# Projecting two tiles with one load of the weights, and parking the second tile's results in DRAM

## The chip, the cores and the metric

The kernel runs on one core of a Trainium2 chip. Times are device microseconds (us) of one execution. The core has a tensor engine (PE), a vector engine (DVE), a scalar engine (ACT), a general engine that here issues the gathers (POOL), and a queue engine that issues most other transfers (SP). Sixteen DMA engines carry all transfers.

## The reference

A two-layer decoder step in float32, for a prompt of 512 tokens (four tiles of 128) and a batch of 8 sequences of 4 new tokens (one tile, padded to 16 rows for each sequence). Each layer is

```
h = rmsnorm(x, norm1_g) * (1 + sc1) + sh1
proj = h @ w_in                      # 1024 x 2824: q, k, v of the DeltaNet, z, b, a, q, k, v of the attention
o_dn = gated_delta(short_conv(proj...))        # carries a state from tile to tile
o_sw = sliding_window_attention(proj..., sinks)
x = x + g1 * (concat(o_dn, o_sw) @ w_out)
h2 = rmsnorm(x, norm2_g) * (1 + sc2) + sh2
x = x + g2 * peer(h2)                # per token: 8 heads x 16 best of 16384 experts, rows of two tables
```

and a last rmsnorm ends it. `peer` scores keys with `h2 @ wq` (1024 x 2048), takes the best 128 experts of a token, and needs 128 rows of 1024 floats from `peer_u` (for dot products with h2) and 128 from `peer_v` (summed with gelu of the dots as weights).

## The kernel before, in words

The work is cut into ten units: for each layer tiles 0 to 3 of the prompt and then the batch tile (unit number u = 5 x layer + tile). A unit is a head (norm, turning h, and the projection by six weight chunks: conv0, conv1, conv2, swq, z, misc), a body (DeltaNet and attention), and an end (wo0, wo1, the second norm, wq0 to wq3, the keys). The head of unit u + 1 is written out beside the tail of unit u, DVE's top-k search (`pairs`, `halves`, `weigh`).

The weights stream through `W`, which has two slots of 16 KB a partition. SP loads the chunks in order, each when the chunk two before it has been used (`freed`, a wait ahead of each load at L473). SP takes its instructions in order, so a wait in it holds all that stand behind it.

The experts are a second stream. A round is two experts of each token: two gathers of 128 rows x 4 KB from `peer_u`, two from `peer_v` (L593, L602, issued by POOL in order), two dot products on DVE (L1250), a gelu and two diagonal matrices on ACT (L813, L805), and sixteen accumulating matmuls on PE (L1552, L1554). `ubuf` and `vbuf` are rings of four rounds. There are 544 rounds, 64 for a prompt tile and 16 for a batch tile. Which round stands where in each engine's program is fixed by hand: the work of a unit is cut into seams (swq, z, misc, qkv, ..., keys, norm1, conv0, ..., hmisc), `DUE` says how many rounds are done by the end of a unit (8, then 52 for a unit, 48 for unit 5, then 64), and the table `SHARE` (of 64) spreads these over the seams. PE adds a round three steps after DVE's dots (`LAG`). Unit 0's own seams have no rounds but in its last stretch, beside head 1, where `FIRST_DUE` places eight.

The projection on PE is in `head` (L1307): the turned h goes to banks B0 and B1 (L1295), conv0 to conv2 and swq are 32 products of 128 x 128 x 128 for a chunk (L1320), z is L1327, misc L1332 and L1334. ACT normalises h on its way from PSUM to hT (L640) and copies results to `uT`, `swqT`, `z`, `kcat`, `kvtok` and `ab` (L633 to L669).

Of the kernel before, what the change touches and what calls it, by code (L numbers as in the profile page):

```python
# [15 lines left out]
F32 = mybir.dt.float32  # L16
# [5 lines left out]
P = 128  # L22
L = 2
# [43 lines left out]
    keys_sb=4, square_sb=4, root_sb=4, acc_ps=1, x_out=1)  # L67
# [12 lines left out]
assert sum(SHARE.values()) == PG  # L80
BATCH_SHARE = SHARE | dict(misc=1, qkv=1, qk=2, kk=1, sup0=1, sup1=1, sup2=1, sup3=1)
# [17 lines left out]

def chunks(u):  # L100
    return [c for c in CHUNKS if u % UNITS == TILES or c not in ("state", "cache")]
# [14 lines left out]
def due(u):  # L116
# [4 lines left out]
    share = BATCH_SHARE if u % UNITS == TILES else SHARE  # L121
# [9 lines left out]
def trunk(nc, ins, outs):  # L131
    with ExitStack() as ctx:
# [56 lines left out]
        pick = sb("pick", [P, 2, P])  # L189

# [28 lines left out]
        const_in, cst, sel_in = sem("const_in"), sem("cst"), sem("sel_in")  # L219
        layer_in, reset, p_stored = sem("layer_in"), sem("reset"), sem("p_stored")  # L220
        hist_in, turned_ps, turned_sb = sem("hist_in"), sem("turned_ps"), sem("turned_sb")
        fin_in, fin_sq, fin_root, fin_out, fin_stored = (sem("fin_" + n) for n in ("in", "square", "root", "out", "stored"))
        peer_order, fin_order = sem("peer_order"), sem("fin_order")
# [15 lines left out]
        mod_out = [sem(f"mod_out{i}") for i in range(2)]  # L239

# [50 lines left out]
        cT = hz[:, 0:KC * 32]  # L291

# [51 lines left out]
        def _(sp):  # L344
# [7 lines left out]
            sp.dma_start(sel[:], ins["sel"]).then_inc(sel_in, 16)  # L352
            sp.dma_start(pick[:, :, :], ins["pick"]).then_inc(sel_in, 16)
# [13 lines left out]
            def prompt_end(layer):  # L367
# [14 lines left out]
                sp.dma_start(hist, ins["hist"][layer]).then_inc(hist_in, 16)  # L382
# [20 lines left out]
            def keep_cache(u):  # L403
# [4 lines left out]
                for n, cache in enumerate(("k", "v")):  # L408
                    sp.dma_start(outs[cache + "_s"][layer, :, 0:P - 4, :],
                                 ins["cache_" + cache][layer, :, 4:P, :]).then_inc(cache_out, 16)  # L410
                    for b in range(NB):
# [6 lines left out]
                         wq0=("wq_ps", 1), wq1=("wq_ps", 2), wq2=("wq_ps", 3), wq3=("wq_ps", 4))  # L418
            last = [None, None]
            for u in range(DUES):  # L420
# [13 lines left out]
                elif tile == 0 or batch:  # L434
                    sp.dma_start(masks[:], ins["masks"][tile]).then_inc(masks_in, 16)
                elif tile == 1:
                    sp.dma_start(masks[:, 2 * P:3 * P], ins["masks"][tile, :, 2 * P:3 * P]).then_inc(masks_in, 16)
                for n, c in enumerate(chunks(u)):
# [4 lines left out]
                    if c == "conv1" and batch:  # L443
                        prompt_end(layer)
# [4 lines left out]
                    if c == "wq0":  # L449
# [4 lines left out]
                        settle()  # L454
                        for v in (G1, SH2, A2):
# [9 lines left out]
                    if c == "wq2":  # L465
                        wait("h2_sb", 1)
                        settle()
                        sp.dma_start(outs["xbuf"][layer + 1, tile], x[:]).then_inc(s["x_mid"], 16)
# [1224 lines left out]
```

## Time and profile before

| | |
|---|---|
| median of 3 runs | 3993.87 us (3986.56 to 4000.39) |
| the profiled execution's own time | 3996.28 us |
| its span, first to last instruction | 3994.4 us |
| granted PE clock, mean | 0.837 |
| moved by DMA | 1501.40 MB |
| read from HBM, written | 1477.56 MB, 22.35 MB |

The profile is of one execution. Busy times are unions, so an engine's share says how much of a stretch it had work under way; a matmul's recorded time overlaps the next one's. "DMA share" is the mean busy share of the 16 DMA engines. "issue" is time in which the engine waited for nothing that the profile shows.

In the rows below, units are found by PE's lines: a head lasts from the first turning of h (L1295) to the end of misc (L1334), a body from there to the first matmul of wo (L1514), and "wo-wq" from there to the next turning of h. Head 1 is 322.6 to 381.9 us, body 1 381.9 to 582.7, wo-wq 2 (unit 2's) 933.5 to 1012.3, head 3 1012.3 to 1081.3, body 3 1081.3 to 1286.1, head 6 2086.5 to 2172.1, wo-wq 7 2821.7 to 2910.5 and head 8 2910.5 to 2990.6.

### The profile page before, as it was taken

How to read it: one execution, taken by the hardware profiler on the slowest of the kernel's cores; microseconds unless marked ns; L12 is line 12 of the kernel's file. 1: busy time of each engine (PE TensorE's matmuls, PEld its weight loads, DVE VectorE, ACT ScalarE, POOL GpSimd, SP SyncE). 2: the span in 40 equal slices, each digit the busy share in tenths (PEclk: the TensorE clock that was granted, in tenths of full speed). 3: DMA queues.
4: the chain of work that ended last, by engine and by line, in shares of the span. 5: the costliest groups of instructions: out<-in, count | busy, mean ns of one | idle time of the engine just before them, and what ended most of it. 6: DMA issues, size and time to landing. Idle time of an engine off the chain costs nothing.

```text
span 3994.4 us, 52435 instructions
## 1 busy us (share of the span) xinstructions
PE 2931.9 (73%) x18620; PEld 1614.9 (40%) x18620; DVE 2663.2 (67%) x6296; ACT 1058.0 (26%) x2514; POOL 2351.9 (59%) x2248
## 2 busy tenths in 40 slices
PE   4777779679767777696697768766886687676756
PEld 3455237235423544372354325422552355243402
DVE  0338767865876787577667665876587658765764
ACT  0213322412332141224222322332223121412121
POOL 0104764775576467456754775577657764775565
PEclk7888889788878888797898889878987888787858
DMA  7958999999999999999999999999999999999998
GB/s 273 359 193 343 409 393 403 392 392 380 387 385 384 377 397 375 355 410 364 387 405 335 394 385 412 387 400 393 405 405 388 406 385 389 397 383 382 357 340 331
DMA packets 361218, 1501.40 MB, mean 376 GB/s; under 512 B 45391, under 2 KB 47823, under 8 KB 341725
## 3 DMA queue, kind: packets, MB, share of 16 engines
q0 software_dynamic: 321568, 1203.39, 77.7%
q1 hardware_dynamic: 37948, 289.41, 18.2%
q10 hardware_dynamic: 1440, 5.24, 0.3%
q8 instruction: 148, 2.42, 0.2%
q14 instruction: 114, 0.93, 0.1%
HBM read 1477.56 MB, written 22.35 MB: 376 GB/s over the span
## 4 chain that ended last, share of the span: by engine, by line
DVE 28%; PE 27%; DMA 22%; issue 10%; POOL 8%; ACT 4%; SPq 1%; DVEq 0%; POOLq 0%; ACTq 0%
DMA vbuf<-in_peer_v,idxs 11%; DVE ubuf L1250 9%; DMA ubuf<-in_peer_u,idxs 7%; PE ACC L1552 6%; POOL ubuf L593 4%; POOL vbuf L602 4%; PE B L1514 4%; PE B L1530 4%; PE B L1320 2%; DMA W<-in_w_big 1%; PE B L1295 1%; PE ACC L1558 1%; DVE J L1102 1%; PE B L1327 1%; DVE J L1135 1%
## 5 line engine op out<-in xcount | busy, mean ns | idle before, releaser
L593 POOL DMA_INDIRECT ubuf<-in_peer_u,idxs x1088 | 1175.3, 1080 | 872.7 <-issue 352.3
L1552 PE MATMUL ACC<-vbuf,diag 64*64 64x512 f32 x4096 | 1242.3, 720 | 590.9 <-DMA vbuf<-in_peer_v,idxs 459.0
L602 POOL DMA_INDIRECT vbuf<-in_peer_v,idxs x1088 | 1141.2, 1049 | 510.6 <-issue 326.3
L1250 DVE CUSTOM_DVE_ANT_0 ubuf<-ubuf,h2p 128x1024 f32<-128x1024 f32 x960 | 1144.7, 1222 | 192.5 <-DMA ubuf<-in_peer_u,idxs 191.5
L1554 PE MATMUL ACC<-vbuf,diag 64*64 64x512 f32 x4096 | 1242.2, 721 | 0.0
L1552 PEld LDWEIGHTS ACC<-vbuf,diag 64*64 64x64 f32 x4096 | 278.9, 152 | 1304.5 <-issue 559.0
L805 ACT ACTIVATE diag<-ident,a 128x128 f32<-128x128 f32 x1024 | 355.3, 395 | 1103.7 <-DVE a L1205 1033.2
L813 ACT ACTIVATE a<-a 128x2 f32<-128x2 f32 x544 | 110.3, 203 | 845.5 <-DVE a L1250 836.8
L1320 PE MATMUL B<-hT,W 128*128 128x128 f32 x2560 | 308.9, 284 | 21.4 <-DMA W<-in_w_big 17.1
L1320 PEld LDWEIGHTS B<-hT,W 128*128 128x128 f32 x2560 | 302.0, 199 | 54.5 <-issue 28.4
L1530 PEld LDWEIGHTS B<-hT,W 128*128 128x128 f32 x2560 | 293.6, 194 | 33.1 <-issue 28.9
L1530 PE MATMUL B<-hT,W 128*128 128x128 f32 x2560 | 300.9, 279 | 0.7 <-issue 0.7
L1554 PEld LDWEIGHTS ACC<-vbuf,diag 64*64 64x64 f32 x4096 | 274.0, 152 | 0.0
L1205 DVE TENSOR_TENSOR a<-a,gates 128x2 f32<-128x2 f32 x544 | 86.2, 159 | 183.5 <-ACT a L813 179.5
L1250 DVE CUSTOM_DVE_ANT_0 ubuf<-ubuf,hz 128x1024 f32<-128x1024 f32 x128 | 153.6, 1223 | 44.0 <-DMA ubuf<-in_peer_u,idxs 43.6
L1558 PE MATMUL ACC<-vbuf,diag 128*128 128x512 f32 x256 | 127.5, 646 | 50.0 <-DMA vbuf<-in_peer_v,idxs 26.8
L1514 PE MATMUL B<-W,hT 128*128 128x512 f32 x320 | 144.2, 610 | 1.6 <-ACT hT L766 1.6
L995 DVE TENSOR_TENSOR uT<-uT,B 128x512 f32<-128x512 f32 x50 | 34.4, 688 | 160.6 <-PE B L1394 160.6
L1097 DVE MAX8 v<-J 128x8 f32<-128x128 f32 x160 | 35.0, 280 | 144.6 <-ACT J L784 144.3
L813 ACT ACT_TABLE_LOAD x96 | 123.2, 1283 | 1.7
L543 POOL DMA_DIRECT2D ubuf<-in_w_ada x16 | 8.8, 548 | 170.3 <-PE ACC L1279 169.4
L1558 PEld LDWEIGHTS ACC<-vbuf,diag 128*128 128x128 f32 x256 | 50.4, 206 | 125.8 <-issue 103.5
(274 smaller groups left out, 3637.4 us busy)
## 6 DMA issues: line engine op xcount, KB each, us to landing
W<-in_w_big SPq DMA_DIRECT2D x110, 2048.0 KB, 10.9
ubuf<-in_w_ada POOLq DMA_DIRECT2D x16, 2048.0 KB, 11.6
ubuf<-in_peer_u,idxs POOLq DMA_INDIRECT x1088
vbuf<-in_peer_v,idxs POOLq DMA_INDIRECT x1088
vbuf<-in_w_ada POOLq DMA_DIRECT2D x8, 2048.0 KB, 13.1
W<-in_w_misc SPq DMA_DIRECT2D x10, 1056.0 KB, 8.3
dram_xbuf<-x SPq DMA_DIRECT2D x10, 512.0 KB, 7.1
xp<-dram_xbuf POOLq DMA_DIRECT2D x10, 512.0 KB, 6.9
```

What stands on the lines that cost most here:

```text
L593: g.indirect_dma_start(out=ubuf[:, i % R, e % G, :], out_offset=None, in_=ins["peer_u"], in_offset=off).then_inc(u_in[e % SLOTS_UV], 16)
L602: g.indirect_dma_start(out=vbuf[:, v // G % R, v % G, :], out_offset=None, in_=ins["peer_v"], in_offset=off).then_inc(v_in[v % SLOTS_UV], 16)
L805: last = A.activation(diag[:, i % R, j, :], pick[:], ACT.Copy, scale=a4[:, i % R, 2, j:j + 1])
L813: A.activation(a4[:, i % R, 1, :], a4[:, i % R, 0, :], ACT.Gelu).then_inc(gelu_sb, 1)
L1205: V.tensor_tensor(a4[:, i % R, 2, :], a4[:, i % R, 1, :], gates[:, u % 2, G * k:G * k + G], ALU.mult).then_inc(ag_sb, 1)
L1250: last = V.tensor_tensor_reduce(row, row, h2s[u], 1.0, 0.0, ALU.mult, ALU.add, a4[:, i % R, 0, j:j + 1])
L1320: last = T.matmul(B[2 + i][:, P * j:P * j + P], blocks(u, c)[:, j, k, :], hT[:, k, :], start=(k == 0), stop=(k == KC - 1))
L1514: last = T.matmul(B[i][:], hT[:, k, :], cols(u, f"wo{i}")[:, k, :], start=(k == 0), stop=(k == KC - 1))
L1530: last = T.matmul(B[(4, 5, 0, 1)[i]][:, P * j:P * j + P], blocks(u, f"wq{i}")[:, j, k, :], hT[:, k, :], start=(k == 0), stop=(k == KC - 1))
L1552: T.matmul(ACC[0][rows, :], diag[rows, i % R, j, rows], vbuf[rows, i % R, j, 0:512], start=first, stop=done, skip_group_check=True)
L1554: last = T.matmul(ACC[1][other, :], diag[rows, i % R, j, rows], vbuf[rows, i % R, j, 512:1024], start=first, stop=done, skip_group_check=True)
L1558: last = T.matmul(ACC[c][:], diag[:, i % R, j, :], vbuf[:, i % R, j, 512 * c:512 * c + 512], start=first, stop=done, skip_group_check=True)
```

## The change

In each layer, tiles 1 and 3 (units 1, 3, 6, 8, `PAIRED`) also project the tile that follows them (units 2, 4, 7, 9, `LIGHT`). A paired head loads the next tile's x into `h` once its own h has been turned (`next_x`), normalises it on DVE, turns it on PE into a new buffer `nextT`, and multiplies each of the six weight chunks with it right after, or ahead of, the unit's own products. ACT copies the six results, one by one, into the two halves of `h` (`staged`), and SP stores each to a DRAM buffer `park`. Ahead of its load of wq2 the paired unit's SP then loads the six pieces from `park` to where the next unit wants them (`unpark`). The light unit doesn't load the six chunks; its PE and ACT only raise the semaphores that others wait for, its DVE skips the first norm. The batch unit is light, so its state chunk is the first that it loads, and `prompt_end` moves ahead of it. A slot of `W` is freed by the second use of a chunk (`park_ps`). Two new tables, `PAIR_SHARE` and `LIGHT_SHARE`, spread the rounds over the seams ahead of and in a paired and a light head. Some semaphores are merged (`const_in`, `spare_square`, `park_in`).

```diff
@@ tables @@
+PAIR_SHARE = SHARE | dict(swq=1, qk=2, rhs=1, scores=2, softmax=2, wo=2,
+                          norm1=2, conv0=2, conv1=2, conv2=4, hswq=3, hz=2, hmisc=2)
+LIGHT_SHARE = SHARE | dict(swq=1, scores=2, softmax=2, wo=2,
+                           norm1=2, conv0=2, conv1=2, conv2=2, hswq=3, hz=2, hmisc=2)
+PROJECTED = ["conv0", "conv1", "conv2", "swq", "z", "misc"]
+PAIRED = [l * UNITS + t for l in range(L) for t in (1, 3)]
+LIGHT = [u + 1 for u in PAIRED]
+PIECES = [512, 512, 512, 512, 512, MISC + P]
 def chunks(u):
-    return [c for c in CHUNKS if u % UNITS == TILES or c not in ("state", "cache")]
+    return [c for c in CHUNKS if (u % UNITS == TILES or c not in ("state", "cache"))
+            and not (u in LIGHT and c in PROJECTED)]
-    share = BATCH_SHARE if u % UNITS == TILES else SHARE
+    share = BATCH_SHARE if u % UNITS == TILES else PAIR_SHARE if u + 1 in PAIRED else LIGHT_SHARE if u + 1 in LIGHT else SHARE
@@ SP @@
+            def next_x(u):
+                layer, tile, _ = place(u + 1)
+                waiter(sp, u)("hT_ps", 2)
+                settle()
...
+                sp.dma_start(h[:], outs["xbuf"][layer, tile] if layer else ins["xs"][tile]).then_inc(next_in, 16)
+            def park(u, i):
+                sp.wait_ge(park_sb, len(PIECES) * PAIRED.index(u) + i + 1)
+                settle()
+                sp.dma_start(parked(i), staged(i)).then_inc(park_out[i % 2], 16)
+            def unpark(u):
...
+                for dst, src in ((uT[:, :, HIST:HIST + P], outs["park"][:, 0:AT_PIECE[3]].rearrange("p (c t) -> p c t", c=CH)),
+                                 (swqT[:, :, :], parked(3).rearrange("p (j n) -> p j n", j=4)),
+                                 (z[:], parked(4)),
+                                 (kvtok[:, 1, :], outs["park"][:, lo:lo + 2 * P]),
+                                 (ab, outs["park"][:, lo + 2 * P:lo + MISC]),
+                                 (kcat[:, 1, :], outs["park"][:, lo + MISC:lo + MISC + P])):
+                    sp.dma_start(dst, src).then_inc(park_in, 16)
@@ SP, in the loop over chunks @@
                         sp.dma_start(outs["xbuf"][layer + 1, tile], x[:]).then_inc(s["x_mid"], 16)
+                        if u in PAIRED:
+                            unpark(u)
...
+                        elif last[at][0] in PAIRED and last[at][1] in PROJECTED:
+                            sp.wait_ge(park_ps, len(PIECES) * PAIRED.index(last[at][0]) + PROJECTED.index(last[at][1]) + 1)
...
                     sp.dma_start(dst, src).then_inc(w_in[c], 16)
+                    if u in PAIRED and c == "conv1":
+                        next_x(u)
+                    if u in PAIRED and 2 <= n < 2 + len(PIECES):
+                        park(u, n - 2)
@@ ACT @@
+                def stage(i):
...
+                    act.wait_ge(park_ps, len(PIECES) * pair + i + 1)
+                    act.wait_ge(park_out[i % 2], 48 * pair + 16 * (i // 2))
+                    src = B[(0, 1, 0, 1, 3, 2)[i]][:, 0:PIECES[i]]
...
+                    last.then_inc(park_sb, 1)
@@ PE, head @@
+                if u in LIGHT:
+                    for i in range(4):
+                        waiter(pe, u - 1)("keys_sb", i + 1)
+                    for name in ("hT_ps", "conv_ps", "swq_ps", "z_ps", "misc_ps"):
+                        pe.sem_inc(s[name], PER_UNIT[name])
+                    yield from HEAD
+                    return
...
+                    if shared and c == "conv1":
+                        pe.wait_ge(next_normed, PAIRED.index(u) + 1)
+                        for n in range(2):
+                            for j in range(4):
+                                k = 4 * n + j
+                                last = T.transpose(B[n][:, P * j:P * j + P], h[:, P * k:P * k + P], ident[:])
+                            last.then_inc(nextT_ps, 1)
+                    if shared and c == "conv2":
+                        pe.wait_ge(nextT_sb, 2 * PAIRED.index(u) + 2)
+                        blocks4("conv0", B[0], nextT).then_inc(park_ps, 1)
+                        blocks4("conv1", B[1], nextT).then_inc(park_ps, 1)
+                    if shared and c == "swq":
+                        pe.wait_ge(park_sb, at + 1)
+                        blocks4("conv2", B[0], nextT).then_inc(park_ps, 1)
                     chunk(u, c)
...
+                    blocks4(c, B[2 + i], hT).then_inc(s["conv_ps" if i < 3 else "swq_ps"], 1)
+                    if shared and c == "swq":
+                        pe.wait_ge(park_sb, at + 2)
+                        blocks4("swq", B[1], nextT).then_inc(park_ps, 1)
                     yield HEAD[1 + i]
                 chunk(u, "z")
+                if shared:
+                    pe.wait_ge(park_sb, at + 3)
+                gate_cols(B[0], hT).then_inc(s["z_ps"], 1)
+                if shared:
+                    wait("uT_sb", 1)
+                    gate_cols(B[3], nextT).then_inc(park_ps, 1)
                 yield "hz"
                 chunk(u, "misc")
+                if shared:
+                    pe.wait_ge(park_sb, at + 4)
+                misc_cols(B[1], hT).then_inc(s["misc_ps"], 1)
+                if shared:
+                    misc_cols(B[2], nextT).then_inc(park_ps, 1)
                 yield "hmisc"
```

## Rows read from the trace of the kernel before

**Rows 1.** The page's head: busy engines, DMA share in 40 slices, two queues.
```profile
span 3994.4 us, 52435 instructions
PE 2931.9 (73%) x18620; PEld 1614.9 (40%) x18620; DVE 2663.2 (67%) x6296; ACT 1058.0 (26%) x2514; POOL 2351.9 (59%) x2248
DMA  7958999999999999999999999999999999999998
...
q0 software_dynamic: 321568, 1203.39, 77.7%
q1 hardware_dynamic: 37948, 289.41, 18.2%
```
**Rows 2.** Busy time in stretches: head 1, body 1, wo-wq 2, heads 3 and 6.
```profile
core 0: us, PE busy (x) PEld busy (x) DVE busy (x) ACT busy (x) POOL busy (x), PEclk, DMA share, GB/s
322.60:381.90 59.30, 54.13 (x380) 42.96 (x383) 54.13 (x173) 22.29 (x43) 21.28 (x21) 0.92 0.83 331
381.90:582.70 200.80, 137.37 (x859) 59.35 (x858) 142.97 (x263) 64.50 (x156) 152.89 (x145) 0.79 1.01 398
...
933.50:1012.30 78.80, 71.43 (x481) 46.15 (x480) 43.72 (x154) 18.31 (x44) 40.15 (x39) 0.93 0.99 394
1012.30:1081.30 69.00, 63.45 (x444) 43.73 (x448) 62.28 (x184) 16.45 (x41) 27.31 (x29) 0.91 0.98 384
...
2086.50:2172.10 85.60, 67.96 (x409) 47.83 (x410) 65.15 (x188) 16.44 (x40) 28.64 (x30) 0.86 0.90 346
```
**Rows 3.** Waits of POOL in head 3: who, for whom, us, times, longest.
```profile
POOL ubuf L593 <- DVE a L1250: 19.1, 3, 10.4
POOL ubuf L593 <- PE ACC L1554: 15.6, 2, 8.0
```
**Rows 4.** Waits in body 1 for gathered rows.
```profile
PE ACC L1552 <- DMA vbuf<-in_peer_v,idxs: 40.9, 31, 5.3
...
DVE ubuf L1250 <- DMA ubuf<-in_peer_u,idxs: 13.8, 11, 2.5
```
**Rows 5.** The line that loads the weight chunks, L484: issue to landing.
```profile
DMA to landing us min/median/max: 5.0/10.7/29.9
```
**Rows 6.** Busy time in stretches: PE at its fullest, DMA's dearest and fastest.
```profile
600.00:700.00 100.00, 93.37 (x782) 71.27 (x782) 76.71 (x253) 23.70 (x59) 47.76 (x48) 0.95 1.00 403
1350.00:1400.00 50.00, 28.95 (x204) 19.08 (x197) 43.09 (x132) 8.47 (x20) 19.86 (x20) 0.76 1.01 342
2600.00:2650.00 50.00, 35.14 (x190) 12.02 (x186) 37.13 (x74) 20.45 (x47) 39.34 (x36) 0.74 1.03 409
```
**Rows 7.** PE's groups in head 3: busy us, mean ns | idle before.
```profile
L1320 PE MATMUL B<-hT,W 128*128 128x128 f32 x256 | 29.8, 277 | 0.0
L1552 PE MATMUL ACC<-vbuf,diag 64*64 64x512 f32 x66 | 19.6, 716 | 4.9 <-ACT diag L805 4.9
...
L1327 PE MATMUL B<-W,hT 128*128 128x512 f32 x16 | 7.1, 599 | 0.6 <-DMA W<-in_w_big 0.6
L1332 PE MATMUL B<-W,hT 128*128 128x264 f32 x16 | 4.4, 435 | 0.0
L1295 PE MATMUL B<-ident,h 128*128 128x128 f32 x8 | 2.0, 428 | 7.4 <-DVE h L879 7.4
L1334 PE MATMUL B<-hT,W 128*128 128x128 f32 x16 | 1.9, 275 | 0.0
```
**Rows 8.** Waits for gathered rows in wo-wq 7 and in head 8.
```profile
DVE ubuf L1250 <- DMA ubuf<-in_peer_u,idxs: 14.9, 11, 2.7
...
PE ACC L1552 <- DMA vbuf<-in_peer_v,idxs: 11.4, 5, 6.5
```
**Rows 9.** PE's projection group in head 1.
```profile
L1320 PE MATMUL B<-hT,W 128*128 128x128 f32 x256 | 32.0, 290 | 4.5 <-DMA W<-in_w_big 2.4 <-ACT hT L640 2.1
```
**Rows 10.** DVE's dot products in head 3.
```profile
L1250 DVE CUSTOM_DVE_ANT_0 ubuf<-ubuf,h2p 128x1024 f32<-128x1024 f32 x16 | 18.9, 1220 | 0.0
```
**Rows 11.** ACT: copies of one bank (ns min/median/max), and head 3's normalising columns.
```profile
L633 ACT COPY uT<-B x30: 568/570/590, 78.7 to 3368.8; 128x512 f32<-128x512 f32 x30
...
L640 ACT ACTIVATE hT<-B,modT 128x128 f32<-128x128 f32 x8 | 2.9, 468 | 2.2 <-PE B L1295 2.2
```

More of the change, by code:

```diff
@@ L633, in channels, with normed @@
                     return A.copy(uT[:, 4 * i:4 * i + 4, HIST:HIST + P], four(B[2 + i]))
[L635 to L642 removed]
+                def normed(dst, ps_done, sb_done):
+                    for i in range(2):
+                        ps_done(i)
+                        for k in range(4 * i, 4 * i + 4):
+                            last = A.activation(dst[:, k, :], four(B[i])[:, k - 4 * i, :], ACT.Identity,
+                                                bias=modT[:, layer, k, 0:1], scale=modT[:, layer, KC + k, 0:1])
+                        last.then_inc(sb_done, 1)
@@ new lines, in head @@
+                if u in LIGHT:
+                    act.sem_inc(s["root_sb"], 1)
+                    act.sem_inc(s["hT_sb"], 2)
+                    yield from ("norm1", "conv0", "conv1")
+                    hists = layer + int(batch)
+                    act.wait_ge(park_in, 16 * (PARK_IN * (LIGHT.index(u) + 1) + hists))
+                    act.sem_inc(s["swq_sb"], 1)
+                    act.sem_inc(s["z_sb"], 1)
+                    if batch:
+                        src = uT[:, :, HIST:HIST + P].rearrange("p c (b t) -> p c b t", b=NB)
+                        A.copy(src[:, :, :, 0:HIST], hist).then_inc(s["uT_sb"], 1)
+                        A.copy(tails, src[:, :, :, HIST + 1:HIST + 4]).then_inc(tails_sb, 1)
+                    else:
+                        act.sem_inc(s["uT_sb"], 1)
+                    act.sem_inc(s["misc_sb"], 1)
+                    yield from ("conv2", "hswq", "hz", "hmisc")
+                    return
@@ L643, in head @@
+                root(u, 1, ss)
+                normed(hT, lambda i: wait("hT_ps", i + 1), s["hT_sb"])
                 yield "norm1"
+                if u in PAIRED:
+                    pair = PAIRED.index(u)
+                    act.wait_ge(spare_square, pair + 1)
+                    A.activation(ss, ss, ACT.Sqrt).then_inc(spare_root, 1)
                 channels(0)
                 yield "conv0"
+                if u in PAIRED and not place(u + 1)[2]:
+                    normed(nextT, lambda i: act.wait_ge(nextT_ps, 2 * pair + i + 1), nextT_sb)
```

171 lines of the change are left out of this document (114 added, 57 removed).

## The prediction

> **What bounds the kernel now.** I read the page's head first [rows 1]: PE is busy 73% of the span, DVE 67%, but the line of DMA shares stands at nine tenths or more from the fifth of 40 slices to the last but one. The gathers on q0 fill 77.7% of the 16 engines' time and the loads on q1, mostly weight chunks, 18.2%; all queues together leave some 3.5% of 3994.4 us, or 140 us, idle. Then I cut the span by PE's stages: head (the input projection), body, and wo to wq [rows 2]. In layer 0 the share is 1.01 in body 1, 0.99 and 0.98 in the stretch wo-wq 2 and in head 3. Only the start (head 1: 0.83) and head 6 (0.90) have room. So fewer bytes are worth time, one for one, as long as nothing else makes the DMA engines idle.
>
> What else could is seen in the same rows. In head 3 PE is busy 63.45 of 69.0 us and DVE 62.28: both are as full as the DMA. The waits of POOL, which issues the gathers, say who leads there: 19.1 us for DVE's dot products and 15.6 us for PE's additions [rows 3], that is, it waited for buffers to come free. In body 1 it is the reverse: PE waited 40.9 us and DVE 13.8 us for gathered rows [rows 4]. Heads are set by the engines, bodies by transfers, and the chunks fill the DMA engines in the heads. The change takes transfers out of four heads and puts PE work into four others.
>
> **The transfers.** Each of the four light units drops five chunks of 2048 KB and one of 1056 KB. A chunk's shortest time from issue to landing is 5.0 us [rows 5], so a light unit saves 5 x 5.0 + 2.6 (by bytes) = 27.6 us, all four 110 us; at q1's mean (18.2% of 3994.4 us for 289.41 MB, 2.51 us/MB) it would be 116. Added are, four times, a tile of x (0.52 MB) and 128 x 2952 floats written and read again (1.51 MB each way): 14.2 MB. No row has such pieces, down to 512 bytes a line, by themselves. From below 2.51 us/MB gives 36 us; from above the dearest stretch I found, 1.01 of 50 us at 342 GB/s or 2.95 us/MB [rows 6], gives 42. I take 39. Net: **-71 us** (-68 to -80).
>
> One window moved 409 GB/s [rows 6], and it is the engines' time per byte that is used up. The Trainium skill ("DMA: Bandwidth & Descriptors", Specifications) puts a core's HBM limit at about 358 GB/s; by that page the 32 MB saved net would be an estimated 90 us, and the forecast 19 us lower. The measured rate is above that limit, so the row decides.
>
> **PE in the paired heads (units 1, 3, 6, 8).** Head 3 shows the pieces [rows 7]: four chunks 29.8 us, z 7.1, misc 4.4 + 1.9, turning h 2.0, and the additions of 66/8 = 8.25 rounds 19.6, or 2.4 us a round. The second tile repeats all but the additions. Its misc (6.3 us) comes after the first tile's misc and lies beside body's DVE start, so 29.8 + 7.1 + 2.0 = 39 us are on PE's path. PAIR_SHARE also gives the seams from norm1 to hz 15 rounds in 64 instead of 10: times 52/64 that is 4.1 more, 9.7 us. So head 3 goes from 69 to 69 + 39 + 9.7 = 118 us. It was taken at a granted clock of 0.91; a stretch with PE busy 93.37 of 100 us had 0.95 [rows 6], and 118 x 0.91 / 0.95 is 113. I take 113.
>
> What can DMA do meanwhile? A round is four gathers of 0.524 MB; at q0's mean (77.7% of 3994.4 us for 1203.39 MB, 2.58 us/MB) 5.4 us. 12.3 rounds are 67, the head's six chunks 27.6, x and parking about 5: 100 us. So the DMA engines would be out of work for 13 us, less what the ring takes. It holds four rounds, 16 gathers. With POOL already waiting in that head for DVE more than for PE [rows 3], u's half is mostly full and v's has room: I allow five gathers, 7 us (0 to 22). Left: 6 us, in head 3 and in head 6 (whose DMA share is 0.90 already), so +12 (0 to 36). In head 8 PE still waits 11.4 us for v rows and in the stretch ahead of it DVE 14.9 us for u rows [rows 8]; with 64 rounds to the unit DMA is well behind there, so 0 (0 to 7).
>
> **The start.** Head 1 takes 59.3 us at a DMA share of 0.83 [rows 2], and FIRST_DUE keeps its eight rounds. Its end moves by 32.0 (its own four chunks [rows 9]) + 7.1 + 2.0 = 41 us, 40 at the better clock. Body 1 waits for gathers (40.9 and 13.8 us, above), so what the ring fetches meanwhile comes back: I allow 12 us of the four rounds' 22 (0 to 20). Start: **+28** (20 to 41).
>
> **Rounds moved out of the bodies.** PAIR_SHARE and LIGHT_SHARE take rounds out of swq, scores, softmax and wo, where the chain runs through DVE. DVE saves some 2.7 us a round there (two dots of 1220 ns [rows 10] and their small companions), DMA loses 5.4 us of work: 2.7 us of idle for a moved round, unless the ring holds it. Three seams x 0.81 x 2.7 = 6.6 us a body; I take 2 in each of four bodies of shorter units, **+8** (0 to 26). The light heads are covered: their DVE work (62.28 us in head 3, two or three more rounds of 2.7) comes to about 69 us, DMA's (11 rounds and wo0, wo1) to about 70, and PE has none of its 43 us of projection.
>
> **What is added to queues.** ACT copies six pieces at 570 to 590 ns and eight columns at 468 ns [rows 11], 6.5 us a paired head where it is busy 16.45 of 69 [rows 2]: hidden, by PE's longer head; if that cover went, 6.5 us x 4 at most. DVE's extra norm, 1.2 + 0.75 us and a square root by ACT, is hidden the same way. The light heads lose the same amounts. On SP every park waits for ACT, and behind it stand the next weight chunk and later the mod rows and keys; the six loads of parked pieces stand ahead of wq2. conv2 can only be loaded when conv0 has been used twice, one chunk (7.5 us) before it is wanted, against a median of 10.7 us to landing [rows 5]: bounds 0 and 3.5 us a head. Since DMA has room in just that stretch I take 0, the 5.0 us end. The batch units' state and hist come earlier: between 0 and -9.
>
> **The sum.** -71 + 12 + 28 + 8 = -23. The profiled execution took 3996.3 us (span 3994.4, 1.9 around it), 2.4 over the median of 3993.9. From 3996.3 that is 3973; laid on the median, **3971 us**, 0.6% faster.
>
> **Rivals.** (a) The ring and the better clock cover all of it: heads and bodies cost nothing and the start 20, so -71 + 20 = -51, 3943. For it: each term above has 0 as its end. The Trainium skill ("Trainium Kernel Development and Optimization", Best Practices) would have TensorE judged by weight-load time and not by matmul busy time. By that page head 3, with 43.73 us of loads in 69.0 [rows 2], has 25 us of room. Against: the four chunks ran in 29.8 us with no idle time before them [rows 7], so a second pass can't be fitted between them.
> (b) PE becomes the bound and the trade loses. The place is the four paired heads, where PE is busy over 90% before any of it. At 118 us and with a ring that is full on entry each of heads 3 and 6 leaves DMA idle for 18 us, head 8 for 7, the start costs 41 and the bodies 26: -71 + 36 + 7 + 41 + 26 = +39, 4033. It turns slower once the idle time added passes 71 us. For it: POOL's waits [rows 3]. Against: layer 1's heads wait for DMA [rows 8].
> (c) SP is late with weights: conv2 by 3.5 us and wq2, behind the six loads (4.6 us of transfers by the price above), by 4.6, four times each: +32 on the forecast, about 4003. For it: PE waited 2.4 us for chunks in head 1 though they were asked for earlier [rows 9]. Against: wq2 must wait for wq0's use anyway.
>
> **How the numbers follow.** Forecast 0.40 (3955 to 3990), (a) 0.20, (c) 0.15, (b) 0.25. A measurement of this kernel can't tell less than 0.3%, 12 us, from no change, so 3982 and 4006 are the bounds. Faster: (a) 0.20 and three quarters of the forecast, 0.50. Same: the rest of the forecast, most of (c), a little of (b): 0.24. Slower: 0.26. The range leaves out a tenth at either end: 3938 to 4030.
>
> **What would show it.** In the profile after: 1469 MB moved, 32 less than before; light heads of about 70 us with PE under half busy; head 3 of 105 to 120 us with a DMA share of 0.9 to 1.0 (below 0.85 is rival (b), 1.0 rival (a)); head 1 near 97 us and body 1 with shorter waits for gathers; PE waits on W chunks under 5 us a head (more is rival (c)). The forecast is wrong if the idle DMA time of the paired heads adds up to more than 30 us, or if bodies 2 and 5 fall below a share of 0.95.

## The result

The changed kernel takes 4149.55 us (median of 4, 4143.43 to 4166.32) against 3997.13 us: a ratio of 1.0377 [1.0348, 1.0405], 3.8% slower. The forecast was 3971 us, 0.6% faster, so it has the wrong sign and misses by 179 us; even rival (b), which allowed most for a loss, was 117 us short. The profiled execution took 4146.45 us, 150 us more than that of before.

The page's head of the changed kernel, to be read against [rows 1]:

```profile
span 4144.6 us, 52527 instructions
...
PE 2964.5 (72%) x18620; PEld 1629.7 (39%) x18620; DVE 2661.0 (64%) x6296; ACT 1038.3 (25%) x2492; POOL 2351.7 (57%) x2248
...
DMA  7957998899889999999998999899999999999998
...
q0 software_dynamic: 321568, 1203.39, 76.6%
q1 hardware_dynamic: 47612, 257.34, 16.0%
```

It moves 32 MB less, as meant, PE has the same number of matmuls, and the line of DMA shares still stands at eight or nine tenths. By the reading of the prediction such a kernel ought to be shorter. The stretches, in the cut of [rows 2] (head 1, body 1, heads 3, 6 and 8; columns as there):

```profile
317.10:421.20 104.10, 97.41 (x692) 82.11 (x696) 62.65 (x187) 28.28 (x60) 30.12 (x31) 0.94 0.72 273
421.20:601.60 180.40, 123.58 (x810) 58.53 (x810) 128.44 (x239) 60.37 (x144) 131.45 (x124) 0.80 0.98 375
1037.60:1156.40 118.80, 111.56 (x820) 84.41 (x824) 76.92 (x213) 25.91 (x64) 51.80 (x51) 0.96 0.86 329
2152.90:2283.90 131.00, 116.59 (x777) 88.20 (x778) 75.15 (x208) 27.80 (x68) 48.58 (x49) 0.92 0.81 299
3002.20:3132.10 129.90, 117.61 (x868) 85.31 (x870) 84.46 (x228) 28.50 (x72) 64.72 (x63) 0.96 0.95 371
```

Head 1 went from 59.3 to 104.1 us, head 3 from 69.0 to 118.8, head 6 from 85.6 to 131.0, each with PE busy for nine tenths of it. Body 1 went from 200.8 to 180.4, with fewer gathers in it (124 instructions on POOL for 145).

Light heads have no projection on PE, so for sums over all units I cut the span once more: a head from the last keys matmul of the unit before to DVE's first step with the misc columns, a body from there to the first wo matmul, wo-wq from there to the last keys matmul. In this cut light head 2 is, before and after:

```profile
649.30:732.20 82.90, 69.00 (x489) 44.71 (x488) 73.35 (x224) 23.48 (x54) 37.95 (x38) 0.90 1.00 397
```
```profile
683.70:769.10 85.40, 37.79 (x201) 9.48 (x200) 77.60 (x222) 14.92 (x42) 45.27 (x45) 0.67 0.83 297
```

PE's work fell from 69.0 to 37.8 us and the chunks are gone, yet the stretch is 2.5 us longer: DVE is busy 77.6 of 85.4 us. (The prediction's 70 us for a light head are meant in the first cut, in which head 2 took 68.2 us before, from 658.6 to 726.8.)

Sums over the stages, in us, from the profiles of all kernels (differences to before; E1 to E14 are the experiments below):

| | paired heads 1, 3, 6, 8 | light heads 2, 4, 7, 9 | bodies 1 to 9 | wo-wq 1, 3, 6, 8 | the rest | span |
|---|---|---|---|---|---|---|
| before | 349 | 362 | 1980 | 300 | 1003 | 3994.4 |
| after | +198 | +5 | -70 | +33 | -15 | +150 |
| E1 light loads short | -2 | -13 | +4 | -13 | -2 | -27 |
| E2 PE twice | +112 | +1 | +9 | -5 | +5 | +122 |
| E3 light PE short | -1 | -9 | +7 | +12 | +6 | +15 |
| E4 both short | -1 | -15 | +5 | -11 | -2 | -25 |
| E5 pieces after wq | +198 | +31 | -61 | -21 | -7 | +139 |
| E6 old shares | +159 | -45 | +9 | +42 | +1 | +166 |
| E7 second pass short | +125 | +2 | -65 | +30 | -14 | +77 |
| E8 all loads short | -6 | -12 | -4 | -21 | -16 | -59 |
| E9 half rows | -6 | -14 | -2 | -20 | -26 | -68 |
| E10 pieces after wq2 | +196 | +3 | -54 | +33 | -14 | +164 |
| E11 light top-k short | +202 | -35 | -71 | +39 | -13 | +122 |
| E12 rounds to heads | +45 | +66 | -44 | -17 | -5 | +44 |
| E13 every other v | -5 | -12 | -176 | -17 | -34 | -244 |
| E14 no v | -6 | -14 | -239 | -16 | -51 | -326 |

One execution of the same kernel differs from another by up to some 40 us (before by 3986.56 to 4024.94; E3's profiled one was the longest of its ten), and E2 and E3 show 5 to 12 us in columns that their edits don't touch. So single columns are read to about 10 us, and totals by the ratios below. The columns of a row are parts of the span and add up to it by construction.

### The profile page after: what moved, and what is told of

It reads as the page before. It is cut to its first block, busy times and chain, and to the rows that moved or that the text cites. A ratio compares the mean times of both kernels' runs of the same rounds, so it can differ in the third digit from the quotient of the medians.

```text
span 4144.6 us, 52527 instructions
## 1 busy us (share of the span) xinstructions
PE 2964.5 (72%) x18620; PEld 1629.7 (39%) x18620; DVE 2661.0 (64%) x6296; ACT 1038.3 (25%) x2492; POOL 2351.7 (57%) x2248
## 3 DMA queue, kind: packets, MB, share of 16 engines
q0 software_dynamic: 321568, 1203.39, 76.6%
## 4 chain that ended last, share of the span: by engine, by line
DVE 30%; PE 29%; DMA 18%; issue 10%; POOL 7%; ACT 4%; SPq 2%; DVEq 0%; POOLq 0%; ACTq 0%
DVE ubuf L1391 10%; DMA vbuf<-in_peer_v,idxs 7%; PE ACC L1741 6%; POOL ubuf L678 4%; DMA ubuf<-in_peer_u,idxs 4%; PE B L1719 4%; PE B L1454 4%; PE B L1703 3%; POOL vbuf L687 3%; DMA W<-in_w_big 3%; PE B L1461 2%; PE B L1436 1%; DVE J L1243 1%; DVE J L1276 1%; DVE J L1280 1%
## 5 line engine op out<-in xcount | busy, mean ns | idle before, releaser
L1741 PE MATMUL ACC<-vbuf,diag 64*64 64x512 f32 x4096 | 1281.6, 743 | 650.3 <-DMA vbuf<-in_peer_v,idxs 407.7
L1743 PE MATMUL ACC<-vbuf,diag 64*64 64x512 f32 x4096 | 1281.3, 744 | 0.0
L1741 PEld LDWEIGHTS ACC<-vbuf,diag 64*64 64x64 f32 x4096 | 290.1, 157 | 1420.6 <-issue 649.9
L1719 PE MATMUL B<-hT,W 128*128 128x128 f32 x2560 | 304.4, 282 | 55.3 <-DMA W<-in_w_big 54.5
L1719 PEld LDWEIGHTS B<-hT,W 128*128 128x128 f32 x2560 | 297.7, 197 | 84.6 <-DMA W<-in_w_big 61.7
L1743 PEld LDWEIGHTS ACC<-vbuf,diag 64*64 64x64 f32 x4096 | 284.8, 157 | 0.0
L1454 PE MATMUL B<-hT,W 128*128 128x128 f32 x1536 | 181.5, 281 | 16.3 <-DMA W<-in_w_big 12.0
L1454 PEld LDWEIGHTS B<-hT,W 128*128 128x128 f32 x1536 | 178.1, 196 | 24.5 <-DMA W<-in_w_big 13.0
L1454 PE MATMUL B<-nextT,W 128*128 128x128 f32 x1024 | 123.4, 285 | 12.5 <-ACT nextT L725 7.9
L1454 PEld LDWEIGHTS B<-nextT,W 128*128 128x128 f32 x1024 | 121.6, 201 | 19.8 <-ACT nextT L725 9.5
```

The source lines that it names most:

```text
L1454: last = T.matmul(bank[:, P * j:P * j + P], blocks(u, c)[:, j, k, :], src[:, k, :], start=(k == 0), stop=(k == KC - 1))
L1719: last = T.matmul(B[(4, 5, 0, 1)[i]][:, P * j:P * j + P], blocks(u, f"wq{i}")[:, j, k, :], hT[:, k, :], start=(k == 0), stop=(k == KC - 1))
L1741: T.matmul(ACC[0][rows, :], diag[rows, i % R, j, rows], vbuf[rows, i % R, j, 0:512], start=first, stop=done, skip_group_check=True)
L1743: last = T.matmul(ACC[1][other, :], diag[rows, i % R, j, rows], vbuf[rows, i % R, j, 512:1024], start=first, stop=done, skip_group_check=True)
```

## The experiments

The theory that stood behind the forecast: the DMA engines' time is the bound, so what the transfers lose is won. The rival: PE and DVE set the heads, and the share of about 1.0 only keeps them company.

**Does less to load give time? (E1, E3, E4, E8; all on the kernel before.)**

E1 shortens the six chunks of the light units, E3 their matmuls, E4 both:

```diff
+                    if u in LIGHT and c in PROJECTED:          # E1, E4
+                        dst, src = dst[:, 0:128], src[:, 0:128]
...
+                ks = 1 if u in LIGHT else KC                   # E3, E4
-                        for k in range(KC):
+                        for k in range(ks):
```

> The kernel before, in which units 2, 4, 7 and 9 load only the first 128 of the 4096 (2112) columns of each of their six projection chunks; all waits and all matmuls stay, so these units' projections are made of what the slot held before, and their results differ. It takes 45 MB of transfers away and nothing else. Theory 'transfers' (my prediction: the DMA engines set the pace, their time is worth time one for one): 5 x 4.8 + 2.5 = 26 us a unit, about -105 us, 3890. Theory 'engines' (the heads are set by PE and DVE, freed DMA time is not time): -30 to 0 us, with the four light heads within 3 us of those before.

> The kernel before, in which the heads of units 2, 4, 7 and 9 do only the first of the eight products that each output block sums (their projections are partial); loads and waits stay. It takes some 38 us of PE work out of each of the four light heads. Theory 'engines': DVE, busy 0.84 to 0.88 there, sets the head next, so a head gains what DVE sat idle, 5 to 12 us: -20 to -50 in all. Theory 'transfers': the bytes are the same, so 0 to -10.

> The kernel before with both cuts in units 2, 4, 7 and 9: short loads and one product in eight. It is all that the change gives, without any of its costs. Theory 'transfers': -105 to -115. Theory 'engines': the light heads are DVE's, 8 to 14 us shorter each, with what the next bodies gain -35 to -70; PE's 38 us in each of the light heads are then of no use, while the same 38 us cost their full length in the paired heads.

E1: 3971.36 us, 0.993 [0.9899, 0.9961], 29 us under before. E3: 3996.39 us, 0.9993 [0.9977, 1.0009]. E4: 3968.28 us, 0.9913 [0.9884, 0.9941], 33 us under. E1 takes nearly the whole of the removed transfers away and adds nothing; the prediction gave that 110 us, and it is worth 29. E3's expectation by the engines missed too: PE relief alone is worth nothing in the run. In these heads DVE is at least as full as PE (73.35 and 69.00 of 82.9 us in light head 2, above). In the profiled execution they gain 9 us, and wo-wq 1 and 3 take 6 and 5 us more, with PE busy all through at a granted clock of 0.91 for 1.00. E8 goes all the way and shortens every weight chunk from unit 1 on:

```diff
+                    if u and (c in BIG or c == "misc"):
+                        dst, src = dst[:, 0:128], src[:, 0:128]
```

> The kernel before, in which all units but the first load only the first 128 columns of every weight chunk (projection, wo, wq): some 190 MB less, 450 us of all DMA engines' time at the price that rows of before give; matmuls and waits stay, results differ. Theory 'transfers': the DMA engines set the time of the kernel, so -300 us or more until something else bounds. Theory 'engines': only what the engines wait for gathered rows and chunks can go, and the chain through DVE and PE stays: -60 to -160 us, DMA share about 0.85 to 0.9.

3943.64 us, 0.988 [0.9857, 0.9902]: 210 MB less on q1 (289.41 to 79.14) and 49 us won. Body 1 and head 2 of E8, in the second cut:

```profile
381.20:585.20 204.00, 134.78 (x834) 60.37 (x834) 141.10 (x261) 63.60 (x151) 155.43 (x143) 0.80 0.98 373
651.90:734.60 82.70, 67.11 (x488) 44.52 (x488) 73.37 (x224) 23.36 (x54) 37.72 (x38) 0.92 0.69 237
```

Head 2 has a DMA share of 0.69 for 1.00 and the same length, 82.7 us for 82.9. It wasn't waiting for transfers, and all eight heads of the first two columns lose only 19 of their 711 us. In body 1 the share stays at 0.98, with almost nothing but gathers; what sets the bodies is asked further below.

**What does the second pass cost by itself? (E2 on before, E7 on after.)**

```diff
+                passes = 2 if u in PAIRED else 1               # E2
...
+                    for _ in range(passes):
                         for j in range(4):
                             for k in range(KC):
...
-                        for k in range(KC):                    # E7
+                        for k in range(1 if src is nextT else KC):
```

> The kernel before, in which the heads of units 1, 3, 6 and 8 run each chunk's matmuls twice into the same bank; results are the same, nothing else is added. It is the PE half of the change by itself. Theory 'transfers': the ring of four rounds takes up a part, as in the prediction: the start 28 to 40 us, the other three heads 6 to 18 us each, in all +45 to +95. Theory 'engines': each head grows by the whole second pass, 44 us of PE, so +150 to +180, 4145 to 4175, with the paired heads 40 to 48 us longer.

> The changed kernel in which the products with the second tile sum only the first of eight (the light units' projections are partial); norm, turning, copies, parking and loading stay. Theory 'engines': the second pass costs here what it costs by itself, 113 us in the kernel before with every pass run twice, so 4150 - 100 = about 4050, 30 to 60 us over the kernel before: what is left is the parking, the queue and the waits less the 35 us that the light units give. Rival: the parking itself is dear, and less than 70 us come back.

E2: 4117.77 us, 1.0283 [1.0263, 1.0303], 117 us over before, between what the two theories said. It is all in the paired heads (+36, +32, +21 and +22 us). Head 3 before and in E2, second cut:

```profile
1003.00:1086.70 83.70, 69.16 (x489) 45.14 (x488) 73.33 (x224) 23.48 (x54) 38.15 (x38) 0.90 0.98 385
```
```profile
1029.30:1145.50 116.20, 108.38 (x809) 81.76 (x808) 73.29 (x222) 23.26 (x54) 41.13 (x41) 0.96 0.84 315
```

PE's busy time rose by 39 us and the stretch by 32.5, at a DMA share of 0.84: in layer 0 little covers the pass. In layer 1 about half of it is covered; there PE had idle time in the head, 17.6 of 85.6 us in head 6 [rows 2]. The bodies don't get it back (+9). That also refutes rival (a), whose room beside the weight loads would have hidden all of it. E7: 4072.88 us, 1.0196 [1.0174, 1.0218]. Without seven eighths of the second pass the changed kernel wins 77 us, between the 100 expected and the 70 of the rival, and still loses 80: the pass is about half of the loss.

**Moving rounds, and the parked pieces. (E6, E5, E10; all on after.)**

```diff
-    share = BATCH_SHARE if u % UNITS == TILES else PAIR_SHARE if u + 1 in PAIRED else LIGHT_SHARE if u + 1 in LIGHT else SHARE
+    share = BATCH_SHARE if u % UNITS == TILES else SHARE       # E6
```

> The changed kernel with the table SHARE of before for all prompt units, so that no rounds are moved from the bodies to the heads. Theory 'engines': a round costs PE 2.4 us in a paired head and DVE 2.7 us in a light head or a body's DVE-bound seams, so moving it is worth next to nothing: -15 to +15 us, with paired heads 10 to 15 us shorter, light heads 5 to 8 us shorter and bodies 10 to 15 us longer each. Theory 'transfers': the paired heads then have less for the DMA engines to do, 4 rounds x 5.4 us, and the whole is 20 to 60 us slower.

4173.45 us, 1.0452 [1.0431, 1.0473]. The moved rounds help: without them the kernel is 0.7% or 24 us slower still, which the expectation gave to the transfers' theory (20 to 60). The table shows another way. The rounds take 79 us out of the bodies and put 39 into the paired heads and 50 into the light ones, 10 more than they take; what they win lies in wo-wq (9) and the other stretches (17), and no run says why. The prediction had them as a loss of 8.

E5 queues the loads of the parked pieces on SP behind wq3, E10 right behind wq2:

```diff
-                        if u in PAIRED:
-                            unpark(u)                          # was ahead of wq2
...
+                if u in PAIRED:
+                    unpark(u)                                  # E5: after the loop over chunks
...
+                    if u in PAIRED and c == "wq2":
+                        unpark(u)                              # E10
```

> The changed kernel with the six loads of parked pieces issued after the unit's last chunk (wq3) and not ahead of wq2. Theory 'queue' (the stretch wo-wq of the paired units grew by 15.5, 10.7, 1.3 and 5.6 us since wq2 waits behind the six loads): all of that comes back, -25 to -35 us, and PE's waits for W chunks in those stretches (13.7 and 8.9 us in units 1 and 3) fall below 3 us. Rival: the stretches grew since the paired heads left the rings and ACT behind; then less than 10 us come back.

> The changed kernel, but the six loads of the parked pieces of a paired unit are queued on SP right behind wq2 instead of ahead of it. If the 33 us that the four stretches from wo to wq gained come from wq2 standing behind those six loads, these stretches go back to within 3 us of the kernel before (as they did with the loads behind the whole of wq, where the light heads lost 8 to 10 us since the pieces then came late), and the light heads now stay where they are in the changed kernel: the run is 25 to 35 us under the changed kernel, near 4118. If any delay of the loads costs the light heads, some 4127 as in that run. If wq was late for another reason, no difference.

E5: 4126.88 us, 1.0325 [1.0303, 1.0348], 0.5% or 23 us under after (25 to 35 expected). Its wo-wq stretches are those of before or shorter (-21 in the sum for +33), and the light heads pay for the late pieces (+31 for +5). E10: 4162.15 us, 1.043 [1.0397, 1.0464], not the 4118 expected: its wo-wq sum is after's. The rows of wo-wq 1 say why. In after, PE's wait for a chunk, the line that loads the chunks and its landing times:

```profile
PE B L1719 <- DMA W<-in_w_big: 13.7, 1, 13.7
...
L565 SPq DMA_DIRECT2D W<-in_w_big x6: 327/328/1062, 608.8 to 678.3; - x6
...
DMA to landing us min/median/max: 8.0/9.1/23.5
```

In before, in the same stretch, PE had no such wait and the chunks landed in

```profile
DMA to landing us min/median/max: 9.5/10.7/11.7
```

After's wq2 is issued at 633.3 us, 31.7 behind the stretch's start as in before; it stands in the queue behind the six pieces and takes 23.5 us to land, until 656.8, when PE's wait ends. In E10 the pieces stand behind wq2, and two of the six issues (ns) are

```profile
L489 SPq DMA_DIRECT2D swqT<-dram_park x1: 10078/10078/10078, 643.9 to 643.9; - x1
...
L489 SPq DMA_DIRECT2D kcat<-dram_park x1: 637/637/637, 658.3 to 658.3; - x1
```

SP is held from 643.5 to 659.0 us by issuing them, and wq3, behind them now, is asked for at 659.1, 49 us into the stretch where it was 41 in before; PE waits 5.5 us for it. So the expectation had the right culprit and the wrong place: the chunk behind the six loads is late, and only behind the last chunk is there none that PE soon wants.

**What holds the light heads? (E11 on after.)**

```diff
+                if short:
+                    return                                     # in pairs(): the one-hot picks
...
-                    pairs(0)
+                    pairs(0, u + 1 in LIGHT)
...
```

> The changed kernel, but in the four stretches that hold the light heads DVE leaves out six operations of each of the four steps of the second top-k stage (the one-hot picks of index and score, 16.6 us of DVE a head at 0.69 us each); the result is not the reference's. After's light heads take 85 us with DVE busy for 0.91 of it and PE for 0.44 to 0.58. If DVE sets them, they fall by 12 to 17 us each to about 70 us, and the run by 40 to 65 us. If the transfers set them (DMA theory: freed engine time is not worth anything while the share is near 1), they keep 85 us and the run falls by less than 10 us.

4104.47 us, 1.0251 [1.0207, 1.0296], 1.2% under after. Light head 2 of E11:

```profile
696.10:765.80 69.70, 39.38 (x201) 7.83 (x200) 62.21 (x198) 14.92 (x42) 45.38 (x45) 0.68 0.96 364
```

69.7 us for 85.4, with 15.4 us less of DVE and the same PE. Heads 2 and 7 lose 16 us each, heads 4 and 9 only 6 and 2 (12 to 17 each expected). DVE sets at least the first two; in the batch heads something else is near.

**What sets the bodies? (E9, E12, E13, E14; all on before.)**

From the fifth round on E9 gathers half rows, with as many gathers as before:

```diff
-                    g.indirect_dma_start(out=ubuf[:, i % R, e % G, :], out_offset=None, in_=ins["peer_u"],
+                    g.indirect_dma_start(out=ubuf[:, i % R, e % G, half(i)], out_offset=None, in_=rows_of("peer_u", i),
...
+                return slice(0, D) if i < R else slice(512 * (i // R % 2), 512 * (i // R % 2) + 512)
```

> The kernel before, but from the fifth round on every gather fetches half a row (512 floats, 2 KB) for each of its 128 indices instead of a whole one (4 KB), and the dot products and matmuls go on over the buffer's full width; the result is not the reference's. Half of the 1203 MB of gathers leaves the queue, the number of instructions on every engine stays. In before, the bodies are where PE and DVE wait for gathered rows (40.9 and 13.8 us in body 1, rows 4). If bytes set the bodies, body 1 (199 us) falls towards the time of its engines, by 40 us or more, and with ten such bodies the whole run by 300 us or more. If the issuing on POOL or the chain of a round through DVE sets them, the bodies fall by less than 10 us each and the run by under 100 us. In both cases the heads, which the earlier runs found to be held by PE and DVE, change by less than 5 us each.

3942.83 us, 0.9882 [0.9849, 0.9915]: 566 MB less and 48 us won, none of it in the bodies. Body 1 before and in E9, second cut, and POOL's groups in E9's:

```profile
383.60:582.70 199.10, 135.67 (x846) 58.90 (x842) 141.27 (x261) 63.30 (x151) 151.70 (x143) 0.79 1.01 398
```
```profile
381.60:580.70 199.10, 131.20 (x838) 60.42 (x834) 140.71 (x261) 63.44 (x152) 156.74 (x142) 0.81 0.70 207
```
```profile
L608 POOL DMA_INDIRECT vbuf<-in_peer_v,idxs x70 | 80.3, 1147 | 21.3 <-issue 18.3 <-PE ACC L1560 3.0
L599 POOL DMA_INDIRECT ubuf<-in_peer_u,idxs x70 | 75.9, 1085 | 21.3 <-issue 20.4 <-PE ACC L1560 0.9
```

199.1 us, as in before to a tenth, at a DMA share of 0.70 for 1.01 and 207 GB/s for 398. With the bytes the packets went too, from 321568 on q0 to 183328. So the waits for gathered rows [rows 4] were not waits for bytes or packets. POOL's groups in body 1 of before are the same:

```profile
L593 POOL DMA_INDIRECT ubuf<-in_peer_u,idxs x71 | 77.7, 1094 | 26.3 <-issue 19.5 <-DVE a L1250 4.9 <-PE ACC L1554 1.8
L602 POOL DMA_INDIRECT vbuf<-in_peer_v,idxs x70 | 72.9, 1041 | 21.3 <-issue 20.7 <-PE ACC L1554 0.6
```

A gather is 1.07 us of POOL and 0.29 of gap, whatever its bytes: (77.7 + 72.9 + 19.5 + 20.7) / 141 = 1.35 us, 5.4 us for the four of a round, and 191 of the 199 us go into it. E13 leaves out every second v gather, E14 all of them, and leave the other engines' work as it is:

```diff
+                    if v // G >= R and v % G:                  # E13; E14 without "and v % G"
+                        continue
...
+                    if i < R or not j:                         # E13; E14 without "or not j"
                         pe.wait_ge(v_in[i % R * G + j], (i // R + 1) * 16)
```

> The kernel before, but from the fifth round on every second gather of v rows is left out (PE multiplies what an earlier gather left in that slot; the result is not the reference's): POOL issues three gathers a round instead of four, DVE, ACT and PE do what they did. In body 1 of before POOL's 143 instructions and their gaps take 192 of 199 us. If issuing sets the bodies, a quarter less of it takes 30 to 48 us off each of the bodies 1 to 3 and more off the longer ones, 250 us or more in all. If the order of the rounds through DVE, ACT and PE sets them (a chain that POOL and the transfers only keep up with), they stay within 10 us, as they did when half the bytes were left out, and the run falls by less than 80 us.

> The kernel before, but from the fifth round on no gather of v rows is issued at all (PE goes on multiplying what the first ones left in the four slots; the result is not the reference's): POOL issues two gathers a round instead of four. If issuing sets the bodies, they fall to what DVE needs (141 of 199 us busy in body 1, plus its waits on the chain of the body: 165 us or less), 300 us or more in all, and little more than in the run with every other v gather left out. If the chain through DVE, ACT and PE sets them, they stay above 185 us, PE's waits for v rows (40.9 us in body 1) turn into waits for ACT's diagonals or DVE, and the run falls by less than 120 us.

E13: 3763.41 us, 0.9439 [0.9413, 0.9465]. E14: 3670.36 us, 0.9202 [0.9176, 0.9228]. Bodies 1 and 6 of E13, then of E14:

```profile
382.90:557.60 174.70, 121.56 (x855) 59.91 (x847) 139.52 (x259) 63.77 (x154) 119.15 (x105) 0.83 0.93 346
2084.90:2294.80 209.90, 156.04 (x878) 79.68 (x876) 163.03 (x304) 70.48 (x175) 146.89 (x128) 0.85 0.93 339
```
```profile
382.30:559.00 176.70, 119.69 (x843) 61.64 (x835) 139.74 (x261) 63.25 (x152) 82.12 (x70) 0.82 0.68 235
2081.40:2275.80 194.40, 151.24 (x879) 77.26 (x877) 161.75 (x304) 70.23 (x175) 103.32 (x86) 0.88 0.75 253
```

A quarter of the issues takes 24 us off body 1 (expected 30 to 48) and 25 off body 6 (235.3 before); a half takes no more off body 1 (expected: 165 us or less) and 41 off body 6. Leaving bytes out shortened neither body (199.1 and 241.3 us in E9), leaving issues out shortens both: POOL's issuing sets them, and below it lies a second floor, at 175 us in body 1 and at or under 194 in body 6. There DVE is busy for 0.79 and 0.83 of the time. That it is the chain through DVE, PE and ACT, which E13 already meets in layer 0, is argued from that; no run shortened the chain. The heads don't move by more than 7 us in E9, E13 and E14.

E12 uses that on the kernel before, with the change's share table alone:

```diff
+HEAD_SHARE = SHARE | dict(swq=1, scores=2, softmax=2, wo=2,
+                          norm1=2, conv0=2, conv1=2, conv2=2, hswq=3, hz=2, hmisc=2)
-    share = BATCH_SHARE if u % UNITS == TILES else SHARE
+    share = BATCH_SHARE if u % UNITS == TILES else HEAD_SHARE
```

> The kernel before with nothing but the change's LIGHT_SHARE used for every unit outside the batch units and the first one: three to four rounds a unit move from swq, scores, softmax and wo into the head, no tile is paired. The run with half rows left body 1 at 199 us although the DMA share fell to 0.70: there POOL is busy 151.7 us with 143 gathers and has 40.2 us of gaps between issues, 192 of 199 us. If issuing the gathers on POOL (1.34 us each, 5.4 us a round) sets the bodies, each of the bodies 1 to 3 and 6 to 9 loses 10 to 17 us, as in the changed kernel, and its head gains 7 to 11 us (2.7 us of DVE a round, which is busy 0.88 there): the run is 10 to 50 us under the kernel before. If the transfers set the bodies, as the prediction held, moved rounds leave the DMA engines idle in the bodies and the run is 0 to 30 us over it.

4033.94 us, 1.0087 [1.0061, 1.0113]: 0.9% slower, where 10 to 50 us less was expected. Head 2 and body 2 of E12:

```profile
643.60:742.40 98.80, 73.65 (x512) 47.25 (x512) 79.72 (x228) 26.27 (x63) 54.85 (x53) 0.87 0.96 382
742.40:933.50 191.10, 132.16 (x807) 61.08 (x803) 137.37 (x251) 59.62 (x141) 137.76 (x129) 0.76 0.99 384
```

Body 2 loses 10 us for three rounds, 3.4 a round and not 5.4, and head 2 gains 16, more than the 6.4 of DVE's work: there PE now waits 17.7 us for v rows, 6.0 before. So a shorter body is paid for in the head, and moved rounds don't pay by themselves; why they do in the changed kernel (E6), no run shows. Of the runs that compute the reference's result none beats the kernel before; the best of the changed ones, E5, is 3.3% over it.

## Why the prediction was wrong

**The first step failed: "fewer bytes are worth time, one for one".** It rested on DMA shares of about 1.0 [rows 1, 2]. The transfers' -71 us was the largest term; the part of it that saves is worth 29 us by itself and not 110 (E1), and 210 MB or 566 MB less are worth 49 and 48 (E8, E9). Two rows misled. q0's time over its bytes gave 5.4 us of DMA for a round, and POOL's issuing is 5.4 us a round too, so a queue that was fed at POOL's pace looked like engines that could give no more. And "waits for gathered rows" in body 1 [rows 4] were read as waits for transfers, while the same waits (40.4 us on PE) stand in E9 with a share of 0.70. The Trainium skill ("Perfetto Trace Analysis", Identifying the Most-Contended Engine) says that sixteen DMA engines make their occupancy misleading; body 1 agrees, with 1.01 and 0.70 at 199.1 us. The Trainium skill ("Perfetto Trace Analysis", What "DMA-bound" means) counts as one kind of DMA-bound kernel that in which the issuing engine's sequencer is solid with DMA slices, which are descriptor generation and not data movement. Body 1 agrees in part: by E9 and E13 POOL's issuing sets it, but POOL isn't solid there, with 150.6 us of gathers in 199.1 and 40.2 us of gaps between them. For [rows 3] I had looked at POOL only as one who waits, in a head; in body 1 its own busy time and the gaps put down to "issue" were the row to add up. The transfers do count in some places: in wo-wq 6 before, PE waited 7.9 us for v rows at a granted clock of 0.91, and in E1, E8, E9 and E13 it waited for none, at 0.95 to 1.00.

**PE in the paired heads: the length was right, the cover was not.** Head 3 was forecast at 118 us, 113 at the better clock, and took 118.8 (at that clock, 0.96, so 6 us over); head 1 at 99 and took 104.1; heads 6 and 8 grew by 45 and 50 us, where 44 and more were to be expected. Of these 44 us the prediction counted only 6 in heads 3 and 6 and none in head 8, since "what can DMA do meanwhile" filled the rest. With the transfers not the bound in these heads, it counts: +198 for the forecast's 12 + 28. E2 gives the pass alone +112; of the rest, 39 are the moved rounds (E6), and some 47 the second turning, norm, copies and waits, which no run took apart. These parts are rough, since they don't simply add: without seven eighths of the pass 125 of the 198 stay (E7).

**Moved rounds: the wrong sign.** The forecast was +8, for idle DMA in the bodies. The bodies lost 70 us. Body 1 lost 14: it has 3 rounds less on PE, and 19 POOL instructions less (124 for 143 in the second cut), as POOL ran ahead in the longer head (41 instructions for 32). That is some 26 us of issuing by the price above, so issuing gives the sign and not the size; with 131.5 us and some 35 us of gaps POOL no longer fills the 185.1 us of this body. Of the heads' side, +39 and +50, the prediction had the paired part in its 118 us.

**Light heads: about the length forecast, and no gain in it.** 70 us in the first cut, where head 2 had taken 68.2, is 2 us more than before; in the second cut it is 2.5 us more, 85.4 for 82.9. The forecast was right that DVE's work would fill them (77.6 us, E11). But the chunks that they drop gave nothing like 27.6 us a unit (E1), and what the whole relief gives, 45 us in the four heads without the moved rounds (E6), the moved rounds use up.

**Rival (c) was right in mechanism, and its sum by luck.** Both of its chunks were late. In the changed kernel PE waited for wq2 13.7, 8.9, 14.4 and 16.1 us in the four wo-wq stretches, where 4.6 us each had been put (1.51 MB at the prediction's own price are 4.2). It was issued as early as before and, in wo-wq 1, landed 12 us later. For conv2, PE waited 1.5, 2.8, 3.3 and 2.5 us in the four paired heads, where 3.5 had been put: in head 3 it was asked for at 1079.5 us, landed at 1089.3, and the wait ended at 1089.4. All waits for wq chunks (L1719) and for conv chunks and swq (L1454), over the run and then in head 3:

```profile
  PE B L1719: 54.5, 6
...
  PE B L1454: 12.0, 5
```
```profile
PE B L1454 <- DMA W<-in_w_big: 2.8, 1, 2.8
```

So the +32 met the +33 of wo-wq by a price for wq2 that was a third of the wait, with conv2's 14 beside it. E5 shows that the loads' place is the cause: moved, they give back 54 us of wo-wq and cost the light heads 26. The prediction took 0 here, with "DMA has room" and "wq2 must wait for wq0's use anyway".

**Rival (b) named the mechanism and the place,** the paired heads with PE over 90% and idle DMA. Of the marks that were set, one was met in full: idle DMA in the four heads is 0.28 x 104 + 0.14 x 119 + 0.19 x 131 + 0.05 x 130 = 77 us, over 30. Head 3's share of 0.86 stayed just over 0.85, and bodies 2 and 5 (second cut) kept 0.97 and 0.96, over 0.95. But its price was idle DMA time beside a gain of 71, so it came to +39 and not +150. The stated range was also too narrow for it: it ended at 4030, while (b), with a chance of 0.25, stood at 4033. Rival (a) fell with E2.

By the measured stages the sum is +198 + 5 - 70 + 33 - 15 = +151; that it meets the spans' difference of 150 is by construction. What stays open: why batch heads gain little from less DVE work (E11), what the 47 us in the paired heads are made of beyond the 10 us of waits for conv2, and why such different runs as E1, E4, E5, E8, E9 and E12 to E14 all take 11 to 21 us off the four wo-wq stretches, nearly all in layer 1, beyond the waits for rows named above.

## What to carry to other kernels

A DMA share near 1.0 isn't yet a bound: add up the issuing engine's busy time and its "issue" gaps in the same stretch, and before pricing saved bytes, shorten them in a run that does nothing else. Ask of every stage separately what sets it, and count a longer engine there in full unless the engine that waits is shown to catch up later. Small loads put into a queue of large ones cost the next large one, by landing time or by issue time, and behind the last of them they come late themselves (E5).

## What the runs showed of the hardware

A gather of 128 rows costs POOL the same for 2 KB and for 4 KB rows (1.09 and 1.15 us in E9, 1.09 and 1.04 before), and its transfers' recorded time isn't a property of its bytes: for the same 1203.39 MB q0's packets took 77.7% of 3994.4 us before (3104 us), 76.6% of 4144.6 after (3175) and 81.7% of 3934.9 in E8 (3215). An issue on SP, usually 0.33 us, took 10.1 us for one of the parked pieces in E10. PE's granted clock fell where its work went: a mean of 0.67 of full speed, between the levels of 1.2 and 2.4 GHz, in light head 2 with PE busy 37.8 of 85.4 us, for 0.90 with 69.0 of 82.9 us before.
